# Two seams of a hybrid decoder trunk: the dense block's last down projection ordered by token tile, and the last scatter by column half

**Profiler page.** How to read it: one execution, slowest core, us unless ns; L and a number is a source line. 1 busy time by engine, 2 the same in 40 slices (tenths; PEclk the granted TensorE clock), 3 DMA queues, 4 the chain that set the end, 5 groups by cost and what they waited for, 6 DMA issues and landing times.

```text
span 1511.0 us, 19413 instructions
## 1 busy us (share of the span) xinstructions
PE 1470.2 (97%) x6957; PEld 1209.5 (80%) x6957; DVE 1165.6 (77%) x944; ACT 984.0 (65%) x844; POOL 43.2 (3%) x46
## 2 busy tenths in 40 slices
PE   7989999998999999999999999999999999999995
PEld 7968888887987778888888888888888888888874
DVE  5885444445796688888888888888888888888895
ACT  5765434434596567777777777777777777777773
POOL 0100000000000100000000000000000000001000
PEclk9999999999999999999999999999999999999998
DMA  9545555554321499999999999999999999999992
GB/s 312 173 162 167 187 175 193 179 182 137 129 84 43 159 311 371 356 374 382 363 367 383 365 361 388 365 356 385 380 349 384 380 353 371 387 367 356 391 387 95
DMA packets 219382, 438.56 MB, mean 290 GB/s; under 512 B 7966, under 2 KB 10014, under 8 KB 219344
## 3 DMA queue, kind: packets, MB, share of 16 engines
q1 hardware_dynamic: 214912, 425.75, 79.0%
q0 software_dynamic: 2896, 10.49, 1.7%
q10 hardware_dynamic: 1536, 1.80, 0.4%
HBM read 432.24 MB, written 5.77 MB: 290 GB/s over the span
## 4 chain that ended last, share of the span: by engine, by line
PE 78%; issue 15%; DVE 3%; ACT 2%; DMA 1%; POOL 1%; DVEq 0%; POOLq 0%; SPq 0%; ACTq 0%
PE ps L1330 24%; PE ps L1332 24%; PE ps L1331 24%; PE ps L1504 3%; PE ps L1432 2%; DVE w_lo L790 1%; ACT w_hi L427 1%; DMA y_rows<-normed_f 0%; DMA res<-in_x 0%; PE ps L1597 0%; PE ps L1386 0%; DVE xt_lo L812 0%; POOL xt_lo L403 0%; DVE rg L891 0%; PE ps L1513 0%
## 5 line engine op out<-in xcount | busy, mean ns | idle before, releaser
L790 DVE TENSOR_TENSOR w_lo<-raw,w_hi 128x2048 fp32r<-128x2048 f32 x404 | 922.3, 2294 | 252.1 <-ACT w_hi L427 251.9
L427 ACT ACTIVATE w_hi<-raw 128x2048 fp32r<-128x2048 f32 x404 | 773.9, 1919 | 347.9 <-PE ps L1332 342.1
L1330 PE MATMUL ps<-w_lo,xe_hi 128*128 128x512 f32 x896 | 360.5, 402 | 1.6 <-DVE w_lo L790 1.5
L1332 PE MATMUL ps<-w_hi,xe_hi 128*128 128x512 f32 x896 | 354.2, 395 | 0.0
L1331 PE MATMUL ps<-w_hi,xe_lo 128*128 128x512 f32 x896 | 354.0, 395 | 0.0
L1330 PE MATMUL ps<-w_lo,ht_hi 128*128 128x512 f32 x560 | 222.0, 396 | 2.6 <-DVE ht_lo L1129 1.4
L1332 PE MATMUL ps<-w_hi,ht_hi 128*128 128x512 f32 x560 | 221.9, 396 | 0.0
L1331 PE MATMUL ps<-w_hi,ht_lo 128*128 128x512 f32 x560 | 221.7, 396 | 0.0
L1330 PEld LDWEIGHTS ps<-w_lo,xe_hi 128*128 128x128 f32 x896 | 169.3, 189 | 42.4 <-DVE w_lo L790 5.5
L1332 PEld LDWEIGHTS ps<-w_hi,xe_hi 128*128 128x128 f32 x896 | 168.9, 188 | 39.6
L1331 PEld LDWEIGHTS ps<-w_hi,xe_lo 128*128 128x128 f32 x896 | 169.3, 189 | 36.8
(11 more groups left out here) (228 smaller groups left out, 1179.1 us busy)
## 6 DMA issues: line engine op xcount, KB each, us to landing
raw<-in_moe_w_gate_up SPq DMA_DIRECT2D x224, 1024.0 KB, 7.6
raw<-in_moe_w_down SPq DMA_DIRECT2D x112, 1024.0 KB, 7.4
raw<-in_ffn_w_gate_up SPq DMA_DIRECT2D x28, 1024.0 KB, 5.1
raw<-in_ffn_w_down SPq DMA_DIRECT2D x14, 1024.0 KB, 5.0
raw<-in_cnv_w_pw SPq DMA_DIRECT2D x12, 1024.0 KB, 5.1
raw<-in_rec_w_in SPq DMA_DIRECT2D x8, 1024.0 KB, 12.1
raw<-in_rec_w_out SPq DMA_DIRECT2D x4, 1024.0 KB, 5.3
y_rows<-normed_f POOLq DMA_DIRECT2D x7, 512.0 KB, 6.9
```

The lines of the kernel that those rows point to most:

```text
L427: nc.scalar.activation(w_hi[:, part, :], raw[:, slot_n, :], ACT.Copy).then_inc(hi_ready, 1)
L790: nc.vector.tensor_tensor(w_lo[:, part, :], raw[:, slot_n, :], w_hi[:, part, :].bitcast(F32), ALU.subtract).then_inc(lo_ready, 1)
L1330: nc.tensor.matmul(dst, sh, ml, start=start, stop=False, skip_group_check=loose)
L1332: return nc.tensor.matmul(dst, sh, mh, start=False, stop=stop, skip_group_check=loose)
```

**Timings so far.**

- time, median of 3: 1508.95 us
- time of the profiled execution: 1513.28 us
- its span: 1511.0 us
- PE busy: 1470.2 us, 97%
- DVE busy: 1165.6 us, 77%
- ACT busy: 984.0 us, 65%
- POOL busy: 43.2 us, 3%
- DMA: 438.56 MB, mean 290 GB/s

**Computes.**

```python
def rms_norm(x, g):
    y = x * rsqrt(mean(x * x, axis=-1) + 1e-6)
    return y * g
...
h = h + recurrent_block(rms_norm(h, norm_mix[0]), ...)
h = h + swiglu(rms_norm(h, norm_ffn[0]), ffn_w_gate_up, ffn_w_down)   # d_ff = 3584
h = h + conformer_conv_module(rms_norm(h, norm_mix[1]), ...)
h = h + moe_swiglu(rms_norm(h, norm_ffn[1]), router, ...)             # top 2 of 8 experts
return rms_norm(h, norm_out)
```

**Modification.** In the dense block's last step the down projection goes by token tile and each tile's adds, squares, root, scaling and transposes follow by themselves, half row by half row; the transposes now lie in banks 0 to 3, which the next projection writes, so that it waits for `xt_lo` by bank. At the end, the scatter of the first column half stands ahead of the last quarter of the second half's down projection, squares are taken as each piece is added, the root is taken per tile, the final scaling is by half rows (`rest_last(c)` takes `ye_lo` of one half, `add_last(t, c)` is one weighted add, `scatter_last(c)` the four scatter matmuls of one half), and the load of `grow` is issued earlier.

```diff
@@ constants, SP
-TURN_BANKS = ((0, 1, 2, 3), (0, 2, 1, 3), (4, 6, 5, 7))
+TURN_BANKS = ((0, 1, 2, 3), (0, 2, 1, 3), (0, 1, 2, 3))
...
-                sp_.wait_ge(out_ready, t + 1)
+                sp_.wait_ge(out_ready, 2 * t + 2)
@@ POOL
-            root_of_var(2)
+            def roots_by_tile(first):
+                for t in range(TT):
+                    pool.wait_ge(piece_var, first + t + 1)
+                    nc.gpsimd.tensor_tensor(rstd[:, t:t + 1], var[:, t:t + 1], mhalf[:, t:t + 1], ALU.pow).then_inc(piece_rstd, 1)
+            roots_by_tile(0)
...
-            root_of_var(4)
+            roots_by_tile(TT)
@@ ACT
-            split_hi(U_PW1), split_hi(U_PW1 + 1)
-            norm_square(2, normed_c)
+            def square_piece(t, c, keep):
+                s = slice(c * NC, (c + 1) * NC)
+                nc.scalar.activation(keep[:, t, s], res[:, t, s], ACT.Square, scale=D ** -0.5,
+                                     accum_out=ss[:, c, t:t + 1]).then_inc(squares, 1)
+            split_hi(U_PW1)
+            for c in range(2):
+                act.wait_ge(f_piece, c + 1)
+                square_piece(0, c, normed_c)
+            split_hi(U_PW1 + 1)
+            for c in range(2):
+                act.wait_ge(f_piece, TT + c + 1)
+                square_piece(1, c, normed_c)
...
                 rest(WIDE)
+                act.wait_ge(xs_ready, TT)
+                act.dma_start(grow[:, :], A["norm_out"].rearrange("(o n) -> o n", o=1).broadcast_to([P, D])).then_inc(gout_landed, 16)
...
+                for c in range(2):
+                    for t in range(TT):
+                        act.wait_ge(added, TT * c + t + 1)
+                        square_piece(t, c, normed_f)
...
-            act.wait_ge(moe_over, 1)
-            act.dma_start(grow[:, :], A["norm_out"].rearrange("(o n) -> o n", o=1).broadcast_to([P, D])).then_inc(gout_landed, 16)
-            half_squares(0, normed_f)
-            half_squares(1, normed_f)
@@ DVE, dense block
-            add_residual(U_PW1, 4)
-            norm_scale(2, normed_c)
+            def add_ffn(t, c):
+                if t == 0:
+                    dve.wait_ge(ffn_done, c + 1)
+                else:
+                    dve.wait_ge(units_used, U_PW1 - 1 + c)
+                s = slice(c * NC, (c + 1) * NC)
+                nc.vector.tensor_tensor(res[:, t, s], res[:, t, s], ps[:, 4 + 2 * t + c, :], ALU.add).then_inc(f_piece, 1)
+            def piece_square(t, count):
+                dve.wait_ge(squares, count)
+                nc.vector.scalar_tensor_tensor(out=var[:, t:t + 1], in0=ss[:, 0, t:t + 1], scalar=RMS_EPS, in1=ss[:, 1, t:t + 1],
+                                               op0=ALU.add, op1=ALU.add).then_inc(piece_var, 1)
+            def scale_piece(t):
+                dve.wait_ge(piece_rstd, t + 1)
+                for c in range(2):
+                    s = slice(c * NC, (c + 1) * NC)
+                    nc.vector.tensor_scalar(normed_c[:, t, s], res[:, t, s], rstd[:, t:t + 1], None, ALU.mult).then_inc(f_normed, 1)
+            add_ffn(0, 0), add_ffn(0, 1)
+            piece_square(0, 2 * TT * 2 + 2)
+            add_ffn(1, 0)
+            scale_piece(0)
+            add_ffn(1, 1)
+            piece_square(1, 2 * TT * 2 + 4)
+            scale_piece(1)
@@ DVE, end of the last expert
-                dve.wait_ge(combined, 4)
-                for c in range(2):
-                    s = slice(c * NC, (c + 1) * NC)
-                    for t in range(TT):
-                        dve.wait_ge(scattered, TT * c + t + 1)
-                        nc.vector.scalar_tensor_tensor(
-                            out=res[:, t, s], in0=ps[:, LAST_BANKS[t] + c, :], scalar=gate[:, t, NE - 1:NE],
-                            in1=res[:, t, s], op0=ALU.mult, op1=ALU.add).then_inc(added, 1)
...
+                rest_last(0)
+                dve.wait_ge(combined, 4)
+                add_last(0, 0)
+                rest_last(1)
+                add_last(1, 0), add_last(0, 1), add_last(1, 1)
@@ DVE, final norm
-            mean_square(4)
-            dve.wait_ge(rstd_ready, 5)
             dve.wait_ge(gout_landed, 16)
             for t in range(TT):
-                nc.vector.scalar_tensor_tensor(out=normed_f[:, t, :], in0=res[:, t, :], scalar=rstd[:, t:t + 1],
-                                               in1=grow[:, :], op0=ALU.mult, op1=ALU.mult).then_inc(out_ready, 1)
+                piece_square(t, 2 * TT * 4 + TT + t + 1)
+            for t in range(TT):
+                dve.wait_ge(piece_rstd, TT + t + 1)
+                for c in range(2):
+                    s = slice(c * NC, (c + 1) * NC)
+                    nc.vector.scalar_tensor_tensor(out=normed_f[:, t, s], in0=res[:, t, s], scalar=rstd[:, t:t + 1],
+                                                   in1=grow[:, s], op0=ALU.mult, op1=ALU.mult).then_inc(out_ready, 1)
@@ PE
                     for nt in range(4):
                         for k in range(4):
+                            if fresh is not None and kh == 0 and k == 0:
+                                pe.wait_ge(xt_lo_ready, fresh + max(2 * nt + 2, 4))
...
-            ffn_down(NB - 1, U_PW1 - 2)
-            keep_clock(16, 0)
-            turn_tokens(normed_c, normed_ready, 2, TURN_BANKS[2], norm_t)
+            def last_down(t, c):
+                pe.wait_ge(lo_ready, U_PW1 - 1 + c)
+                if c == 0:
+                    pe.wait_ge(f_htlo, TT * (NB - 1) + t + 1)
+                for k in range(4):
+                    ins = project(ps[:, 4 + 2 * t + c, :], (ht_hi[:, t, k, :], ht_lo[:, t, k, :]), (U_PW1 - 2 + c) % PARTS, k,
+                                  start=False, stop=False, loose=True)
+                return ins
+            last_down(0, 0).then_inc(ffn_done, 1)
+            last_down(0, 1).then_inc(ffn_done, 1)
+            last_down(1, 0).then_inc(units_used, 1)
+            last_down(1, 1).then_inc(units_used, 1)
+            for t in range(TT):
+                for k in range(KT):
+                    if k % 4 == 0:
+                        pe.wait_ge(f_normed, 2 * t + k // 4 + 1)
+                    c = (k % 2) * SEQ + t * P
+                    ins = nc.tensor.transpose(ps[:, TURN_BANKS[2][k // 2], c:c + P], normed_c[:, t, k * P:(k + 1) * P], ident[:])
+                    if t == TT - 1 and k % 2:
+                        ins.then_inc(norm_t, 1)
+                if t == 0:
+                    keep_clock(8, 4)
...
-                down(NE * NB - 1, last)
-                pe.wait_ge(place_r, 1)
-                for c in range(2):
...
+                last_down(0, range(4)).then_inc(units_used, 1)
+                last_down(1, range(3))
+                pe.wait_ge(place_r, 1)
+                scatter_last(0)
+                last_down(1, range(3, 4)).then_inc(units_used, 1)
+                scatter_last(1)
```

More of the change, by code:

```diff
@@ L214, in build @@
             "ye_hi_r", "ye_lo_r", "scattered", "added"))
-        moe_over, out_ready = sem("moe_over"), sem("out_ready")
+        out_ready, crowd_over = sem("out_ready"), sem("crowd_over")
+        ffn_done, f_piece, f_normed = sem("ffn_done"), sem("f_piece"), sem("f_normed")
+        piece_var, piece_rstd = sem("piece_var"), sem("piece_rstd")
         xn_landed, zero_row = sem("xn_landed"), sem("zero_row")
@@ L355, in _ @@
             nc.gpsimd.memset(ln_eps[:], LN_EPS).then_inc(consts, 1)
-            root_of_var(3)
+            root_of_var(2)
             nc.gpsimd.memset(zeros[:].bitcast(F32), 0.0).then_inc(consts, 1)
@@ L593, in _ @@
             split_hi(U_MOE), split_hi(U_MOE + 1)
-            act.wait_ge(res_ready, 5)
+            act.wait_ge(res_ready, 3)
             half_squares(0, normed_f)
@@ L597, in _ @@
                 if b == 2:
-                    act.wait_ge(res_ready, 6)
+                    act.wait_ge(res_ready, 4)
                     half_squares(1, normed_f)
@@ L767, in _ @@
                 crowd_pass(N_UNITS)
-            act.wait_ge(moe_over, 1)
-            act.dma_start(grow[:, :], A["norm_out"].rearrange("(o n) -> o n", o=1).broadcast_to([P, D])).then_inc(gout_landed, 16)
-            half_squares(0, normed_f)
-            half_squares(1, normed_f)
+                act.wait_ge(crowd_over, 1)
+                for c in range(2):
+                    for t in range(TT):
+                        square_piece(t, c, normed_f)
         @block.vector
@@ L1045, in _ @@
             mean_square(3)
-            dve.wait_ge(rstd_ready, 4)
+            dve.wait_ge(rstd_ready, 3)
             dve.wait_ge(grow_landed, 16)
@@ L1200, in wide_pass, with rest_last @@
                 split_lo(last + 1)
-                for c in range(2):
+                def rest_last(c):
                     s = slice(c * NC, (c + 1) * NC)
@@ L1204, in wide_pass, with add_last @@
                     nc.vector.tensor_tensor(ye_lo[:, s], ps[:, 4 + c, :], ye_hi[:, s].bitcast(F32), ALU.subtract).then_inc(ye_lo_r, 1)
-                dve.wait_ge(combined, 4)
-                for c in range(2):
```

(44 more changed lines are left out.)

**Forecast.** At two seams PE waits on one chain through DVE, ACT and POOL, so shortening it is exposed. 1508.95 - 1.9 - 2.2 = 1504.85, plus 0.35 for clock risk: 1505.2 us, range 1503.2 to 1507.4.

**Outcome.** Run time stayed within half a per cent, down by 0.19%.

| | before | after |
|---|---|---|
| time, median | 1511.44 us (19 runs) | 1508.29 us (19 runs) |
| lowest to highest | 1508.65 to 1515.49 | 1506.12 to 1510.51 |
| span of the profiled execution | 1511.0 us | 1505.2 us |
| PE busy | 1470.2 us, 97% | 1469.0 us, 98% |
| DVE busy | 1165.6 us | 1166.4 us |

The ratio of the times is 0.9981, with a 95% interval of 0.9974 to 0.9988: 2.9 us faster, between 1.8 and 3.9. The two profiled spans differ by 5.8 us, far more than the medians do, so a single pair of spans is no measure of this change. Stretches of the two traces are. One run of the kernel before, in a later comparison, took 1818.64 us at a granted clock of 0.751 (a slow state) and is left out of every figure here.

What follows compares the result with a forecast made beforehand.

Steps and rivals of the forecast that it cites:

- The dense seam: Behind the dense block's last down matmul: less work left for tile 1's second half, next projection starts 1.9 us earlier.
- the scaling ahead of the first transposes: Dense block's seam: one scaled half instead of two before the first transposes, 0.55 us less.
- the transposes ahead of the first rounding: Dense block's seam: two transposes instead of four before the first rounding, 0.3 us less.
- The root, which was to stay: Dense block's seam: the root stays in the chain behind the last down matmul, with no gain entered.
- Everything after it moves with it: Behind the dense block: the projection starts near 362.8 and all later work shifts by the same 1.9 us.
- The end: Kernel's last seam: fewer squares behind the last add and earlier scaling, so both stores go 2.2 us earlier.
- The last add: Kernel's end: comes 0.5 us later, since the first half's scatter stands ahead of the last down quarter.
- The scaling: Kernel's end: final scaling begins at 1501.0 rather than 1503.40 and takes 2.7 us in halves rather than 2.48.
- The clock: Before the projection, PE idle 2.2 us in one piece instead of 1.4; one drop costs 1.7 us, 0.35 entered.
- The base: Time of the kernel before, 1508.95 us, from which the forecast subtracted both seams' gains.

**Why the prediction was right in its chains and wrong in its time.**

**The main cause.** The kernel gets 1.85 us faster at the dense block's seam (from its last down projection to the next projection) and 2.2 us at its end, because most of the adds, squares, roots and scalings have moved under matmuls or under each other; and it loses 1.5 us again right behind the dense block, because TensorE's clock falls there to half. The dense block's part alone took 1511.2 us, a ratio of 0.9997 to the kernel before; with eight filler matmuls, whose result nobody reads, in PE's idle stretch of 2.1 us, which kept the granted clock at 1.00, it took 1508.93 us, a ratio of 0.9985. The whole change took 0.9981 of the time before without such fillers and 0.9969 with them.

**The dense seam, forecast at 1.9 us: right in the sum.** One add, one square and one scaled half are left behind the last down matmul in place of two of each, and fewer transposes stand before the first rounding. From the first add to the next projection it takes 6.26 us instead of 8.11, 1.85 less. Two of its terms were put too high: the scaling ahead of the first transposes gave 0.38 us (1.11 to 0.73), not 0.55, and the transposes ahead of the first rounding 0.21 (0.75 to 0.54), not 0.3. The root, which was to stay, gave 0.14 us by taking one column instead of two.

**"Everything after it moves with it": right.** The lead at the projection's gated product is unchanged at the norm ahead of the experts, 114 us later, 3.49 us at both places.

**The end, forecast at 2.2 us: right.** The last add was put 0.5 us later, for the scatter ahead of it, and came 0.52 later. The scaling was to start 2.4 us earlier and started 2.27 earlier. Counted from the last split of the hidden rows, the first store started 2.13 us earlier and the kernel ended 2.0 us earlier in the first pair of traces, 2.2 in the mean of four traces with each end.

**The clock: the step that failed in size.** The prediction named the mechanism: PE idle some 2.2 us in one piece instead of 1.4 before the projection, and a possible fall, put at 1.7 us. It then entered that in its sum as a risk of 0.35 us, as if it came in one execution of five. It measured 1.5 us, and the traces show it as a cost of the new order. PE waits 2.12 us for the rounded rows there, and in three of three traces with the reordered seam and no fillers behind its transposes, 19 or 18 matmuls run in 3.4 us where the kernel before ran 28; the next product on DVE comes 1.5 us later. In five traces without that wait (the kernel before, the same with fillers, the end alone, and both reordered kernels with fillers) there was no fall there. Filling the wait removed the fall and 1.5 us of mean time (1506.65 against 1508.13 us, uncertain by about 1 us by the scatter of 6 and 11 runs, an estimate). So 1.9 us gained at this seam came out as 0.4. Three traces do not show that the clock falls there in every execution; that the means differ by about what one fall costs speaks for most of them.

What exactly trips the clock stays open. At this seam the longest wait in one piece separates the eight traces: with 2.12 us the clock fell, with 1.38 and less it did not, though PE's waits add up to the same 2.5 us. No run varied the length of that wait alone, and elsewhere in the same traces this is no rule. Ahead of the dense block's last down projection PE waits twice for less than 0.9 us, here in the kernel before, and right behind the second wait the clock fell in four of the eight traces:

```profile
341.44 1.31 PE L1432 MATMUL ps<-ident,hid 128*128 128x128 f32 x8 [0.84 <-DVE hid L928]
...
343.60 0.74 PE L1330 MATMUL ps<-w_lo,ht_hi 128*128 128x512 f32 x1 [0.85 <-DVE ht_lo L934]
```

And ahead of the kernel's first projection PE waits 2.69 us in one piece in the kernel with the dense seam alone, and the clock stays up (1.00 in the window behind it):

```profile
11.56 1.97 PE L1383 MATMUL ps<-ident,normed_a 128*128 128x128 f32 x16 [0.67 <-DVE normed_a L825]
...
16.21 0.36 PE L1372 MATMUL ps<-xt_lo,w_hi 128*128 128x256 f32 x1 [2.69 <-DVE xt_lo L831]
```

```profile
16.00:19.00 3.00, 2.79 (x23) 2.82 (x24) 3.00 (x6) 2.95 (x2) 0.00 (x0) 1.00 1.05 386
```

In five other traces a wait of 2.64 to 2.68 us at the same place came with a fall.

The time since the last matmul that is not a transpose does not separate the traces of this seam either. The kernel before had 4.50 us with nothing but 1.97 us of transposes in it, and stayed at 1.00; the kernel after had 3.6 us with 1.09 us of transposes in it, and fell. The Trainium skill, in "TensorE: Matmul & The Clock Gate", Part 4: PE-mode transpose, says that a transpose does not count as a busy PE in the way that a matmul does. By that rule alone the kernel before should have been the first to fall, and this case's traces do not bear it out at this seam. The same page of the Trainium skill, under "HAM oscillation", tells of waits for DMA throwing the clock back to its lower level so that the next burst starts slow. Here the wait was for DVE and not for DMA, and the burst began at the full clock and fell 0.75 us into it (0.51 over 3.40 us): the trace agrees that a slow stretch follows a wait, and not that the burst starts with it.

**The base: the step that failed in the absolute time.** 1508.95 us was the median of three runs. Over 19 the kernel before has a median of 1511.44 and spreads from 1508.65 to 1515.49; the profiled execution of the kernel before, on record beside those three, had already taken 1513.28. The forecast time of 1505.2 us and the range from 1503.2 to 1507.4 hung on that base, and the measured 1508.29 us lies above the range; as a difference, 3.75 us were forecast and 3.15 measured between medians. So of the 3.1 us between forecast and measured time, 2.5 are the base and 0.6 the change. That the change came so near is in part luck: the clock took 1.15 us more than was entered for it, and some 0.5 us came back outside the span, which nobody had forecast. The spread itself is mostly clock: of 52 executions of the kernel before, those with a mean granted clock of 0.997 had spans of 1505.6 to 1506.8 us, and those with 0.993 spans of 1510.6 to 1511.6. The traces show falls that last 3.4 us at three other places, each in some of the eight: near 16 us (five), near 343 us (four), near 533 us (six). A range for a time needed that spread, 7 us wide, beside the uncertainty of the change; a single profile had shown three such falls.

**The sum that the runs give.** -1.85 - 2.2 + 1.5 = -2.55 us. The mean span of the kernel before is 1508.82 us (30 runs); that of the kernel after is 1506.37 us (19 runs of the first comparison, 2.45 less) and 1506.15 us (11 runs taken beside those 30, 2.67 less). The time fell by about 0.5 us more than the span: the mean time is 2.5 us above the mean span for the kernel before, also with fillers, and 2.0 to 2.1 for every kernel that holds either part of the change. Where these 0.5 us lie was not found; no trace covers them. The change of the end alone measured weakest against its term: 1.05 us in the mean span of 12 runs, where the traces show 2.2; the interval of its ratio, 0 to 2.6 us faster, holds both.

**What to carry to other kernels.**

Where a reordering shortens the chain behind PE, look at how PE's remaining idle time is cut up, not only at its sum: at this seam a sum of 2.5 us before and after, but cut into 0.36 and 2.12 us instead of 1.15 and 1.37, cost 1.5 us of clock. It is a reason to look and to try fillers, not a rule for where the clock falls, as two other places of the same traces show. A few matmuls into an unused bank, on operands that are ready and that nothing is about to write, filled such a piece without delaying the chain (6.20 us from the add to the projection with them, 6.26 without). And take a base for an absolute forecast from the spread of the executions, not from the median of three; for what a change does, compare stretches between fixed points of the two traces.

**What was not expected of the hardware.**

- At the dense block's seam, the fall of the clock came after the projection had begun, 0.5 to 1.5 us into dense matmuls, and not in the idle stretch before it. It lasted 3.4 us in each of the three traces.
- At one seam the fall repeated in three of three traces, and was absent in five of five without the long wait, while at three other places it came and went from trace to trace.
- The power -0.5 on POOL takes 0.55 us for one column and 0.69 to 0.72 us for two, so two roots by tile cost 1.1 us of POOL time instead of 0.7. At the end, the second is hidden under the scaling of tile 0.
